# Moving sixteen gate projections from the delta-rule chain to between the attention steps of a hybrid decoder layer

## The chip, the cores and the metric

The kernel runs on all eight cores of one Trainium2 chip. Each core does its own share from its own inputs, with no traffic between cores. The metric is the device time of the slowest core, in microseconds (us).

## What is computed

One inference step of one layer, for a prompt of 1024 tokens and eight samples of four new tokens each:

```python
h = rmsnorm(x, norm_mix); proj = h @ w_in        # q/k/v of both branches, z, beta, decay, g_a, g_b
o_a = rmsnorm(gated_delta(...), onorm_a) * silu(z_a)
o_b = rmsnorm(softmax(q1 k1) v - lam * softmax(q2 k2) v, subln_b) * (1 - lam_init)
mixed = sigmoid(g_a) * (o_a @ w_branch[0]) + sigmoid(g_b) * (o_b @ w_branch[1])
x = x + mixed @ w_o
c_gate, c_val = causal_dwconv3(rmsnorm(x, norm_ffn) @ w_up) + b
x = x + (silu(c_gate) * c_val) @ w_down
```

The gates `g_a` and `g_b` have 1024 columns each. They are needed for the first time where `mixed` is formed, after both branches.

## The kernel before

Each core owns 128 tokens of the prompt (with a halo of 2, and its 4 sample tokens: `WN` = 134 columns). It computes keys and values for the whole prefix, and everything after that for its own columns only. Everything is float32. The program is written by hand engine by engine: TensorE (PE), VectorE (DVE), ScalarE (ACT), GpSimd (POOL) and the DMA queue of SyncE (SP) each get a list of instructions in the order in which the code emits them, and semaphores tie the lists together. An engine that waits holds back all that stands behind the wait in its list. There are four stages:

1. **prefix** projects keys, values and decays of all 1024 tokens, and forms and inverts the small blocks of the delta rule.
2. **mixer** is the chain of the delta rule over tiles of 128 tokens. `mixer_steps` writes its order. For tile t the steps are `x` (L1205), `zul` (L1211, L1216), `v` of the tile before (L1265, L1266), `y` (L1223), `kn` (L1245), `z` (L1229), `s` of the tile before (L1296) and `w` (L1252). Between PE steps stand hand-offs to other engines: ACT copies `x`, `y`, `w` and `v` out of their banks (L1337, L1342, L1347), DVE writes `zul`, `kn`, `z` and the state update after `s` (L1414 to L1451). `nqb` and `nqa` (L1196) are norms of the queries.
3. **attention** takes four heads with two softmax maps each. `attention_steps` writes its order: `hs`, `ss` are the scores of halo and sample tokens; `sc{h}{m}` the scores of head h, map m (L1615 to L1618); DVE takes the maximum (L1733), ACT the Exp (L1671), DVE weighs and subtracts the maps into `pr` (L1764 to L1770); `pt{h}0/1` transposes `pr` (L1640), ACT copies it (L1695), `pv{h}` multiplies with the values (L1655 to L1659). `no0`, `no1` are the norms of the output. `early_branches` puts two half products of the next stage ahead of `pt30`.
4. **ffn** has branch products (`br`), `wo`, up and down projections.

The matrices of the projections `own0` to `own27`, of the branches and of the feed-forward arrive as windows of 512 KB in a ring of ten slots (`load_window`, L256); window i is loaded once window i - 10 has been multiplied. `multiply` (L268) does one window: 8 chunks, each matmul of 134 columns recorded as two instructions (x16). `own12` to `own27` are the sixteen gate projections. In `mixer_steps` the function `fill` puts one `own` behind `x` and one behind `kn` of each tile; they use PSUM banks 6 and 7 in turn (the last four bank 3). ACT takes each out of its bank with a Sigmoid of 128x134 into `k.sig` (L1322). In the attention bank 6 holds the outputs of heads 0 and 1, bank 7 those of heads 2 and 3 (`po`), and ACT copies them in `no0` and `no1` (L1701).

SP issues the loads of keys, values and bias for the attention (`load_attention`, L1463 to L1481) among the ring loads, behind window 33; POOL loads the cached keys and values (`load_cache`), the values into the place of `k.hw`, the normed input that the projections read, after `own27`.

Of the kernel before, what the change touches and what calls it, by code (L numbers as in the profile page):

```python
# [23 lines left out]
ACT = mybir.ActivationFunctionType  # L24
# [14 lines left out]
H = 4  # L39
# [4 lines left out]
TA = 4  # L44
# [982 lines left out]
def mixer_steps():  # L1027


    own = iter(range(8, N_WIN))  # L1030
    order = [f"own{i}" for i in range(8)]

    def fill():
        i = next(own, None)
        return [] if i is None else [f"own{i}"]

    for t in range(NT + 1):
        new, old, sample = t < NT, t >= 1, t == PT
        order += (fill() if t == NT else []) + [f"x{t}"] * new + (fill() if new else []) + [f"zul{t}"] * new + [f"v{t - 1}"] * old + (fill() if sample else [])
        order += ([f"y{t}", f"kn{t}"] + fill() if new else []) + [f"z{t}"] * (t < PT) + ["qs"] * (t == 1)  # L1040
        if t == PT - 2:
            order += ["qk"]
        order += [f"o{t - 1}"] * (t - 1 >= PT - 2) + [f"s{t - 1}"] * old + [f"w{t}"] * new + ["nqb"] * (t == 0) + ["nqa"] * (t == 2)
    return order + ["no"]


def mixer_stage(k):
# [13 lines left out]

    banks_of = {"own": lambda i: [6 + i % 2] if i < N_WIN - 4 else [3], "nqb": lambda i: [4, 5], "nqa": lambda i: [4, 5], "x": lambda i: [1], "zul": lambda i: [2, 3] if i < PT else [2],
                "y": lambda i: [1], "z": lambda i: [2], "kn": lambda i: [0], "w": lambda i: [0], "v": lambda i: [4], "s": lambda i: [5],
# [29 lines left out]
    rawq, accq = (sb(n, [P, H, HWN + TA - 1]) for n in ("rawq", "accq"))  # L1093
    vc = k.put("at_vc", [P, PAGES, W], k.m_hw)
    k.at_loaded = kT, v, v_new, kc, vc, bias, hbias, sbias, mask
# [10 lines left out]

    for i in range(N_WIN):
        b, n = use[f"own{i}"][0]
        k.block_done[i] = (done[b], n + 1)

    k.freed = {b: (free[b], k.bank_uses[b]) for b in range(6)} | {b: (o_moved, 1) for b in (6, 7)}
    k.oa_done = oa_done

    def took(eng, s, part=0):
# [20 lines left out]
    def _(sp):  # L1135
# [17 lines left out]
        sp.wait_ge(k.vst_out, 32 * (H + 1))  # L1153
        for i in range(FEW, N_WIN + RING):
            if i == N_WIN + RING - 4:

                read = lambda s: (done[use[s][0][0]], use[s][0][1] + 1)
                load_attention(k, sp, read(f"v{FIRST_TILES - 1}"), read(f"y{PT - 1}"), read(f"z{PT - 1}"))
            if i == FEW + 1:
                load_m(1)  # L1160
                sp.dma_start(Ss[:, :, :], d["state0"]).then_inc(state_in, 16)
            load_window(k, sp, i)
        sp.wait_ge(s_ready, NT)
        sp.dma_start(d["delta_own"], S[:, :, :]).then_inc(k.state_out, 16)
# [3 lines left out]
    @block.gpsimd  # L1168
    def _(pool):
        pool.wait_ge(*k.pe_projected)  # L1170
        pool.memset(U[:, :, :], 0.0).then_inc(cleared[1], 1)
        pool.wait_ge(*k.small_made)
        pool.memset(S[:, :, :], 0.0).then_inc(S_zero, 1)
        load_cache(k, pool, (sq_ready, 2), k.block_done[N_WIN - 1])

# [319 lines left out]
def attention_steps():  # L1495

    order = ["hs", "ss", "sc00", "ht", "sc01", "st"]
    for h in range(H):

        order += [f"sc{h + 1}0", f"sc{h + 1}1"] * (h + 1 < H) + [f"pt{h}0", f"pt{h}1"]  # L1500
        order += [f"pv{h - 1}"] * (1 <= h < H - 1)
    return order + [f"pv{H - 2}", "no0", f"pv{H - 1}", "no1"]


def attention_stage(k):
# [6 lines left out]
    before = dict(k.bank_uses)  # L1512
    use = uses_of(order, lambda s: banks_of[s] if s in banks_of else [2 * int(s[3])] if s[:2] == "sc" else [4 + int(s[3])] if s[:2] == "pt" else [], k.bank_uses)
    sem = lambda n: k.sem(f"at_{n}")
    done, free = k.bank_done, k.bank_free
    k_in, v_in, bias_in, mask_in, kc_in, vc_in = k.at_in
    (q_set, mask_set, chain, maxed, exped, weighed, edge_weighed, edge_ready, moved, halo_set,
     pv_done, sq_ready, ob_done) = (sem(n) for n in (
         "q_set", "mask_set", "chain", "max", "exp", "weighed", "edge_weighed", "edge", "moved",
         "halo_set", "pv", "sq", "ob"))  # L1520
    sb = k.area("at", k.m_x, k.m_free)
# [51 lines left out]
    def _(pe):  # L1573
# [10 lines left out]
        for s in order:  # L1584
# [81 lines left out]
    def _(act):  # L1666
# [10 lines left out]
        for s in order:  # L1677
# [12 lines left out]
            elif s[:2] == "pt":  # L1690
# [103 lines left out]
def ffn_stage(k):  # L1794
# [352 lines left out]
```

## Time and profile before

| what | value |
|---|---|
| runs, us | 714.38, 718.67, 771.6 (median 718.67) |
| the profiled execution, us | 718.26 |
| its span on the slowest core (core 2), us | 716.7 |
| spans of the eight cores, us | 703.0 to 716.7 |
| granted TensorE clock, mean of a core | 0.931 to 0.949 of full speed |
| busy share of the span | PE 86%, DVE 54%, ACT 31%, POOL 17% |

The span runs from the first to the last instruction of the slowest core; 1.56 us of the profiled execution lie around it. In times of the trace the chain of the mixer runs from about 362 to 493 us, the attention from 498 to 562 us. "Granted clock" is TensorE's clock as a share of full speed (2.4 GHz; 0.5 is the lower level of 1.2 GHz). A timeline row gives start, duration, engine, line, what is written and read, the number of instructions merged into it, and in brackets the idle time of the engine before it with the releaser.

### The profile page before, as it was taken

What the parts mean: (1) busy time and instruction counts of PE and PEld (TensorE: products, weight loads), DVE (VectorE), ACT (ScalarE), POOL (GpSimd) and SP (SyncE); (2) the same over time, 40 slices, a digit from 0 to 9 for tenths busy, and PEclk for the clock granted to TensorE, in tenths of its full rate; (3) what the DMA queues carried; (4) which work ended last, traced back from release to release, by engine and by line L of the source; (5) the groups of instructions that cost most, each with busy time, mean ns of one, the idle gap of its engine ahead of it and who ended that gap; (6) DMA issues with size and microseconds to landing.
All of it is one profiled execution on the core that took longest, in us unless ns stands there. A gap on an engine that the chain in (4) does not pass through costs nothing.

```text
span 716.7 us, 12298 instructions; the slowest of 8 cores (703.0 to 716.7 us)
## 1 busy us (share of the span) xinstructions
PE 614.2 (86%) x4249; PEld 562.2 (78%) x4249; DVE 386.1 (54%) x614; ACT 223.5 (31%) x495; POOL 120.7 (17%) x77
## 2 busy tenths in 40 slices
PE   1788896887989989986179899996989899999998
PEld 1488795776889978986168799983558889999998
DVE  0685499776554799943015543325464626666610
ACT  2534555342555513221024322112234113222200
POOL 0243122557452214130001000000000000000000
PEclk9989899797999999998689999996999999999999
DMA  7701030011113012478823222293000596888791
GB/s 178 208 30 32 28 104 30 0 60 64 59 59 89 31 64 67 150 244 241 296 68 103 75 91 89 67 334 135 0 1 1 154 310 217 281 289 286 263 302 56
DMA packets 49462, 92.39 MB, mean 129 GB/s; under 512 B 19773, under 2 KB 29549, under 8 KB 48890
## 3 DMA queue, kind: packets, MB, share of 16 engines
q1 hardware_dynamic: 39018, 85.56, 37.6%
q10 hardware_dynamic: 10064, 5.00, 2.3%
q0 software_dynamic: 320, 1.05, 0.5%
q8 instruction: 35, 0.57, 0.3%
q14 instruction: 25, 0.20, 0.1%
HBM read 81.71 MB, written 9.89 MB: 128 GB/s over the span
## 4 chain that ended last, share of the span: by engine, by line
PE 56%; DVE 20%; issue 7%; ACT 6%; DMA 6%; POOL 1%; ACTq 1%; SPq 1%; DVEq 0%; POOLq 0%
PE banks L268 27%; DMA mx_U<-inverses 4%; DVE px_acc L923 4%; PE banks L274 3%; PE banks L276 3%; PE banks L275 3%; DVE px_sq L929 2%; PE banks L1615 2%; DVE px_term L1007 2%; DMA xT<-in_xT 2%; PE banks L1296 1%; DVE hx L900 1%; DVE px_acc L921 1%; PE banks L1252 1%; PE banks L596 1%
## 5 line engine op out<-in xcount | busy, mean ns | idle before, releaser
L274 PE MATMUL banks<-k_hH,px_hi 128*128 128x344 f32 x384 | 132.0, 344 | 0.9 <-POOL px_lo L642 0.9
L275 PE MATMUL banks<-k_hL,px_hi 128*128 128x344 f32 x384 | 124.9, 325 | 0.0
L276 PE MATMUL banks<-k_hH,px_lo 128*128 128x344 f32 x384 | 124.8, 325 | 0.0
L268 PE MATMUL banks<-ff_hf,ring 128*128 128x134 f32 x704 | 81.2, 278 | 2.3 <-DVE ff_hf L1988 2.3
L268 PEld LDWEIGHTS banks<-ff_hf,ring 128*128 128x128 f32 x704 | 81.1, 189 | 2.4 <-issue 2.4
L274 PEld LDWEIGHTS banks<-k_hH,px_hi 128*128 128x128 f32 x384 | 75.0, 195 | 3.7 <-issue 3.0
L275 PEld LDWEIGHTS banks<-k_hL,px_hi 128*128 128x128 f32 x384 | 74.6, 194 | 2.5 <-issue 1.8
L276 PEld LDWEIGHTS banks<-k_hH,px_lo 128*128 128x128 f32 x384 | 74.1, 193 | 0.0
L268 PE MATMUL banks<-k_hw,ring 128*128 128x134 f32 (+1 forms) x448 | 59.7, 292 | 7.0 <-DMA ring<-in_w_win 7.0
L268 PEld LDWEIGHTS banks<-k_hw,ring 128*128 128x128 f32 x448 | 57.4, 202 | 7.5 <-issue 7.3
L642 POOL TENSOR_TENSOR px_lo<-k_raw_w,px_hi 128x1024 fp32r<-128x1024 f32 x16 | 46.1, 2884 | 80.8 <-ACT px_hi L726 80.6
L929 DVE RECIPROCAL px_sq<-px_sq 128x1032 f32<-128x1032 f32 x8 | 52.8, 6600 | 7.7 <-ACT px_sq L803 7.1
L923 DVE SCALAR_TENSOR_TENSOR px_acc<-px_raw,k_taps_a,px_acc 128x1031 f32<-128x1031 f32 x24 | 39.9, 1663 | 2.6
L268 PE MATMUL banks<-ff_u,ring 128*128 128x134 f32 x352 | 40.5, 277 | 0.0
L268 PEld LDWEIGHTS banks<-ff_u,ring 128*128 128x128 f32 x352 | 40.4, 189 | 0.0
L2002 DVE SCALAR_TENSOR_TENSOR ff_acc<-ff_raw,k_taps_f,ff_acc 128x134 f32<-128x134 f32 x88 | 31.5, 358 | 9.9 <-DVE ff_acc L2002 0.9
L1007 DVE TENSOR_TENSOR px_term<-px_inv,px_mblk 128x1 f32<-128x1 f32 (+30 forms) x31 | 31.5, 1017 | 5.7 <-DMA px_mblk<-m_rows 2.8
L1414 DVE COPY_PREDICATED mx_U<-k_const,banks 128x512 f32<-128x512 int32 x8 | 5.8, 725 | 47.1 <-PE banks L1211 47.1
L573 PE MATMUL banks<-x_sq,k_const 128*128 128x344 f32 x48 | 17.0, 519 | 15.0 <-ACT x_sq L704 15.0
L558 PE MATMUL banks<-px_sq,k_const 128*128 128x344 f32 x48 | 18.7, 535 | 12.8 <-ACT px_sq L697 8.7
L573 PEld LDWEIGHTS banks<-x_sq,k_const 128*128 128x128 f32 x48 | 10.4, 221 | 21.1 <-issue 17.6
L1205 PE MATMUL banks<-mx_U,mx_M 128*128 128x128 f32 x64 | 9.4, 295 | 18.5 <-DMA mx_U<-inverses 18.5
(320 smaller groups left out, 1002.6 us busy)
## 6 DMA issues: line engine op xcount, KB each, us to landing
ring<-in_w_win SPq DMA_DIRECT2D x88, 512.0 KB, 5.3
k_raw_w<-in_w_pre SPq DMA_DIRECT2D x17, 512.0 KB, 3.6
ring<-in_w_down SPq DMA_DIRECT2D x16, 512.0 KB, 5.3
xT<-in_xT SPq DMA_DIRECT2D x3, 1376.0 KB, 14.8
ring<-in_w_down SPq DMA_DIRECT2D x8, 384.0 KB, 4.7
keys<-px_kst SPq DMA_DIRECT2D x4, 516.0 KB, 2.7
at_kT<-keys SPq DMA_DIRECT2D x1, 2064.0 KB, 10.0
m_rows<-px_m ACTq DMA_DIRECT2D x8, 256.0 KB, 2.2
```

The lines of the kernel that those rows point to most:

```text
L268: ins = pe.matmul(out, k.ring[:, r, c * P:c * P + P], act(a), start=first and n == 0, stop=last and n == len(chunks) - 1)
L274: pe.matmul(out, w[0], a[0], start=start, stop=False)
L275: pe.matmul(out, w[0], a[1], start=False, stop=False)
L276: return pe.matmul(out, w[1], a[0], start=False, stop=stop)
L558: ins = pe.matmul(pj[u][:, b, 0:BW], k.c("ones" if q[:2] == "ka" else "ones64"), sq[sqs[q] % 2][:, b * BW:(b + 1) * BW], start=True, stop= ...
L573: ins = pe.matmul(pj[1][:, b, 0:BW], k.c("ones"), x_sq[:, c, thirds(b)], start=(c == 0), stop=(c == KC - 1))
L642: pool.tensor_tensor(lo[i % 2][:, :], k.raw_w[i % 2][:, :], hi[i % 2][:, :].bitcast(F32), ALU.subtract).then_inc(lo_ready, 1)
L923: ins = dve.scalar_tensor_tensor(A[:, 0:OUT], R[:, t:t + OUT], tap(t), A[:, 0:OUT], ALU.mult, ALU.add)
L929: dve.reciprocal(sq[q % 2][:, :], sq[q % 2][:, :]).then_inc(inverted, 1)
L1007: link(dve.tensor_tensor(term[:, 0:i, 0:i], above, repeat(mblk[:, i, 0:i], i), ALU.mult))
L1615: pe.matmul(out, qz[m][:, h * OWN:h * OWN + OWN], kT[:, h, c0:c0 + 512], start=True, stop=False)
L2002: link(dve.scalar_tensor_tensor(A, R[:, part, t:t + WN], tap(t), A, ALU.mult, ALU.add))
```

## The change

`own12` to `own27` leave the chain and are written among the attention steps: six of them around `hs`, `ss`, `sc00`, `ht` and `sc01`, then up to four in a head. There all sixteen use bank 7, one after the other. ACT copies each out of bank 7 into `k.sig` unchanged, and a single Sigmoid over all 2144 columns of `k.sig` (step `sig`) stands behind head 1's output. The attention output keeps bank 6 alone: heads 0 and 1 are copied out by a new step `ev`, and `pv2` waits for it. `br0` on DVE waits for the Sigmoid. SP issues ring windows up to 21 in the mixer, then `load_attention`, then the state outputs, then windows from 22. The cached values go to another place, free once `s8` is done.

```diff
+N_EARLY = 12
...
-    own = iter(range(8, N_WIN))
+    own = iter(range(8, N_EARLY))
...
-    banks_of = {"own": lambda i: [6 + i % 2] if i < N_WIN - 4 else [3], ...
+    banks_of = {"own": lambda i: [6 + i % 2], ...
...
-    vc = k.put("at_vc", [P, PAGES, W], k.m_hw)
+    vc = k.put("at_vc", [P, PAGES, W], k.m_xs + 12800)
...
-        for i in range(FEW, N_WIN + RING):
-            if i == N_WIN + RING - 4:
-
-                read = lambda s: (done[use[s][0][0]], use[s][0][1] + 1)
-                load_attention(k, sp, read(f"v{FIRST_TILES - 1}"), read(f"y{PT - 1}"), read(f"z{PT - 1}"))
+        for i in range(FEW, N_EARLY + RING):
...
+        load_attention(k, sp, read(f"v{FIRST_TILES - 1}"), read(f"y{PT - 1}"), read(f"z{PT - 1}"))
...
-        load_cache(k, pool, (sq_ready, 2), k.block_done[N_WIN - 1])
+        load_cache(k, pool, (sq_ready, 2), read(f"s{PT}"))
...
-    order = ["hs", "ss", "sc00", "ht", "sc01", "st"]
+    own = iter(range(N_EARLY, N_WIN))
+    fill = lambda: [f"own{i}" for i in [next(own, None)] if i is not None]
+    order = fill() + ["hs"] + fill() + ["ss"] + fill() + ["sc00"] + fill() + ["ht"] + fill() + ["sc01"] + fill() + ["st"]
     for h in range(H):
 
-        order += [f"sc{h + 1}0", f"sc{h + 1}1"] * (h + 1 < H) + [f"pt{h}0", f"pt{h}1"]
-        order += [f"pv{h - 1}"] * (1 <= h < H - 1)
+        if h + 1 < H:
+            order += [f"sc{h + 1}0"] + fill() + [f"sc{h + 1}1"] + fill()
+        order += [f"pt{h}0", f"pt{h}1"] + fill()
+        order += [f"pv{h - 1}"] * (1 <= h < H - 1) + fill()
+        order += ["ev", "sig"] * (h == H - 2)
...
-    pt, po = ([k.bank(b + m) for m in range(2)] for b in (4, 6))
+    pt, po = [k.bank(4 + m) for m in range(2)], k.bank(6)
...
+                if h == 2:
+                    pe.wait_ge(po_moved, 1)
...
+            elif s[:3] == "own":
+                dn = take(s)
+                i = int(s[3:])
+                multiply(k, pe, i, k.bank(7)[:, 0:WN], lambda c: k.hw[:, c, TA - 1:HWN], [(c, c) for c in range(KC)]).then_inc(dn, 1)
...
+            elif s[:3] == "own":
+                fr, _ = took(act, s)
+                act.activation(k.sig[:, int(s[3:]) - 12, :], k.bank(7)[:, 0:WN], ACT.Copy).then_inc(fr, 1)
+            elif s == "ev":
+                act.wait_ge(pv_done, 2)
+                act.activation(win(oraw, 0), po[:, 0:2 * WN], ACT.Copy).then_inc(po_moved, 1)
+            elif s == "sig":
+                act.wait_ge(*sig_moved)
+                act.activation(k.sig[:, N_EARLY - 12:, :], k.sig[:, N_EARLY - 12:, :], ACT.Sigmoid).then_inc(k.sig_ready, 1)
...
-        for i in range(N_WIN + RING, N_SLOTS):
+        for i in range(N_EARLY + RING, N_SLOTS):
...
+                if i == 0:
+                    dve.wait_ge(k.sig_ready, 1)
```

On PE, one tile of the chain stood like this before, from `y` of tile 5 to the first product of `v5` (`k_hw,ring` are gate projections):

```order
L1223 MATMUL banks<-mx_U,mx_M 64x64 x4
L1245 MATMUL banks<-k_const,k_kTa 128x128 x4
L268 MATMUL banks<-k_hw,ring 128x134 x8
L1229 MATMUL banks<-mx_xs,mx_L 64x64 x4
L1296 MATMUL banks<-mx_vn_146,mx_kd_142 128x128 x4
L1252 MATMUL banks<-mx_U,mx_kbg_141 128x128 x4
L1205 MATMUL banks<-mx_U,mx_M 128x128 x4
L268 MATMUL banks<-k_hw,ring 128x134 x8
L1211 MATMUL banks<-mx_xs,mx_L 128x128 x4
L1216 MATMUL banks<-mx_L,mx_xs 64x64 x4
L1265 MATMUL banks<-k_vb,mx_U 128x128
```

And so it stands in the changed kernel, whose lines are one higher here:

```order
L1224 MATMUL banks<-mx_U,mx_M 64x64 x4
L1246 MATMUL banks<-k_const,k_kTa 128x128 x4
L1230 MATMUL banks<-mx_xs,mx_L 64x64 x4
L1297 MATMUL banks<-mx_vn_146,mx_kd_142 128x128 x4
L1253 MATMUL banks<-mx_U,mx_kbg_141 128x128 x4
L1206 MATMUL banks<-mx_U,mx_M 128x128 x4
L1212 MATMUL banks<-mx_xs,mx_L 128x128 x4
L1217 MATMUL banks<-mx_L,mx_xs 64x64 x4
L1266 MATMUL banks<-k_vb,mx_U 128x128
```

Two projections of eight matmuls are gone from the tile; `z` follows `kn` at once, and `zul` follows `x`.

On PE in the attention before, the scores `sc11`, the transposes `pt00` and `pt01`, and the start of `sc20` (`at_qz` are the queries, `at_pr` the weighed probabilities):

```order
L1615 MATMUL banks<-at_kT,at_qz_191 128x512
L1618 MATMUL banks<-at_mask_r,at_ones_r 128x512
L1615 MATMUL banks<-at_kT,at_qz_191 128x512
L1617 MATMUL banks<-at_bias,k_const 128x256
L1618 MATMUL banks<-at_mask_r,at_ones_r 128x512
L1640 MATMUL banks<-k_const,at_pr 128x128 x8
L1615 MATMUL banks<-at_kT,at_qz_190 128x512
```

The same place now, from `own18` ahead of `sc11` to the start of `sc20`:

```order
L269 MATMUL banks<-k_hw,ring 128x134 x8
L1626 MATMUL banks<-at_kT,at_qz_191 128x512
L1629 MATMUL banks<-at_mask_r,at_ones_r 128x512
L1626 MATMUL banks<-at_kT,at_qz_191 128x512
L1628 MATMUL banks<-at_bias,k_const 128x256
L1629 MATMUL banks<-at_mask_r,at_ones_r 128x512
L269 MATMUL banks<-k_hw,ring 128x134 x8
L1651 MATMUL banks<-k_const,at_pr 128x128 x8
L269 MATMUL banks<-k_hw,ring 128x134 x16
L1626 MATMUL banks<-at_kT,at_qz_190 128x512
```

Four projections stand in this head, `own18` ahead of `sc11`, `own19` ahead of the transposes, and `own20` and `own21` back to back behind them.

On ACT, the list of the same head now (`at_e` are the two Exp of head 1, `at_prT` the copies of head 0, `sig` the copies of the projections):

```order
L1687 ACTIVATE at_e_168,at_sums<-banks,at_nmx 128x1024
L1716 ACTIVATE sig<-banks 128x134
L1687 ACTIVATE at_e_169,at_sums<-banks,at_nmx 128x1024
L1716 ACTIVATE sig<-banks 128x134
L1711 ACTIVATE at_prT_179<-banks 128x4x128 x2
L1716 ACTIVATE sig<-banks 128x134 x2
```

Before, two Exp stood here with two copies behind them; the copy of `own18` now stands behind the Exp of `sc10`, and that of `own19` behind the Exp of `sc11`.

## Rows read from the trace of the kernel before

**Rows 1.** Windows: start:end, length, busy us by engine, PEclk, DMA share, GB/s.

```profile
48.00:54.00 6.00, 4.71 (x30) 4.42 (x29) 3.90 (x5) 3.81 (x4) 3.87 (x2) 1.00 0.00 0
372.00:378.00 6.00, 4.97 (x42) 4.65 (x40) 0.68 (x2) 3.09 (x6) 0.00 (x0) 1.00 0.29 90
426.30:438.10 11.80, 11.80 (x109) 11.23 (x109) 4.13 (x7) 2.73 (x6) 0.00 (x0) 1.00 0.30 90
498.30:562.40 64.10, 57.32 (x279) 39.32 (x279) 35.38 (x60) 21.28 (x36) 0.72 (x4) 0.92 0.00 1
```

**Rows 2.** Timeline of PE, tile 5 of the chain: start, duration.

```profile
428.13 1.06 PE L1205 MATMUL banks<-mx_U,mx_M 128*128 128x128 f32 x8
429.02 1.99 PE L268 MATMUL banks<-k_hw,ring 128*128 128x134 f32 x16
430.86 1.05 PE L1211 MATMUL banks<-mx_xs,mx_L 128*128 128x128 f32 x8
...
432.44 0.49 PE L1265 MATMUL banks<-k_vb,mx_U 128*128 128x128 f32 x2
...
434.43 0.68 PE L1223 MATMUL banks<-mx_U,mx_M 64*64 64x64 f32 x8
...
437.45 0.68 PE L1229 MATMUL banks<-mx_xs,mx_L 64*64 64x64 f32 x8
...
439.05 1.09 PE L1252 MATMUL banks<-mx_U,mx_kbg 128*128 128x128 f32 x8
```

**Rows 3.** Timeline of ACT in the chain: copies, a Silu, a Sigmoid.

```profile
377.77 0.60 ACT L1337 ACTIVATE mx_xs<-banks 128x512 f32<-128x512 f32 x1 [0.21 <-ACT mx_rb L1329]
...
386.77 0.63 ACT L1368 ACTIVATE mx_qT<-mx_accq 128x520 f32<-128x520 f32 x1
...
429.29 0.60 ACT L1337 ACTIVATE mx_xs<-banks 128x512 f32<-128x512 f32 x1 [0.30 <-PE banks L1205]
431.12 0.28 ACT L1322 ACTIVATE sig<-banks 128x134 f32<-128x134 f32 x1 [1.23 <-PE banks L268]
...
435.41 0.38 ACT L1337 ACTIVATE mx_xs<-banks 64x256 f32<-64x256 f32 x1 [0.21 <-ACT mx_vn L1347]
```

**Rows 4.** Timeline of PE, two waits of the chain, then `w7` and `v8`.

```profile
373.38 1.13 PE L1252 MATMUL banks<-mx_U,mx_kbg 128*128 128x128 f32 x8 [1.03 <-DVEq L1424]
...
378.70 1.13 PE L1211 MATMUL banks<-mx_xs,mx_L 128*128 128x128 f32 x8 [0.57 <-ACTq L1339]
...
466.64 1.06 PE L1252 MATMUL banks<-mx_U,mx_kbg 128*128 128x128 f32 x8
...
482.28 0.38 PE L1265 MATMUL banks<-k_vb,mx_U 4*4 4x128 f32 x2
```

**Rows 5.** Timeline of DVE in the chain: `z` of tile 0, `kn` of tile 5.

```profile
372.45 0.42 DVE L1422 COPY mx_U<-banks 64x256 f32<-64x256 f32 x1 [1.15 <-PE banks L1229]
...
436.40 0.68 DVE L1434 TENSOR_TENSOR mx_kd<-banks,k_ekd 128x512 f32<-128x512 f32 x1
```

**Rows 6.** Timeline of PE in the attention: `hs`, `sc00`, `sc01`, `sc10`, `sc20`, `sc30`, `pt30`.

```profile
498.31 5.33 PE L1593 MATMUL banks<-at_kT,at_qh 128*128 128x512 f32 x8 [5.00 <-DVE at_mask_r L1725]
...
511.58 1.75 PE L1615 MATMUL banks<-at_kT,at_qz 128*128 128x512 f32 x2 [1.66 <-ACTq L1674]
...
516.57 1.12 PE L1615 MATMUL banks<-at_kT,at_qz 128*128 128x512 f32 x2
...
519.65 1.12 PE L1615 MATMUL banks<-at_kT,at_qz 128*128 128x512 f32 x2
...
528.68 1.78 PE L1615 MATMUL banks<-at_kT,at_qz 128*128 128x512 f32 x2 [2.23 <-ACTq L1674]
...
539.07 1.13 PE L1615 MATMUL banks<-at_kT,at_qz 128*128 128x512 f32 x2
...
550.64 1.06 PE L1640 MATMUL banks<-k_const,at_pr 128*128 128x128 f32 x8 [0.73 <-DVE at_pr L1770]
```

**Rows 7.** Timeline of ACT in the attention: the table load, the Exp of `sc01`.

```profile
508.85 1.28 ACT L1671 ACT_TABLE_LOAD   x1 [14.97 <-DVE at_nmx L1734]
...
521.14 1.11 ACT L1671 ACTIVATE at_e<-banks,at_nmx 128x1024 f32<-128x1024 f32 x1 [2.14 <-DVE at_nmx L1734]
```

More of the change, by code:

```diff
@@ L1059, in mixer_stage @@
     HP = P // 2
-    banks_of = {"own": lambda i: [6 + i % 2] if i < N_WIN - 4 else [3], "nqb": lambda i: [4, 5], "nqa": lambda i: [4, 5], "x": lambda i: [1], "zul": lambda i: [2, 3] if i < PT else [2],
+    banks_of = {"own": lambda i: [6 + i % 2], "nqb": lambda i: [4, 5], "nqa": lambda i: [4, 5], "x": lambda i: [1], "zul": lambda i: [2, 3] if i < PT else [2],
                 "y": lambda i: [1], "z": lambda i: [2], "kn": lambda i: [0], "w": lambda i: [0], "v": lambda i: [4], "s": lambda i: [5],
@@ L1105, in mixer_stage @@
     block = k.program
-    for i in range(N_WIN):
+    for i in range(N_EARLY):
         b, n = use[f"own{i}"][0]
@@ L1112, in mixer_stage @@
     k.oa_done = oa_done
+    read = lambda s: (done[use[s][0][0]], use[s][0][1] + 1)
     def took(eng, s, part=0):
@@ L1512, in attention_stage @@
     before = dict(k.bank_uses)
-    use = uses_of(order, lambda s: banks_of[s] if s in banks_of else [2 * int(s[3])] if s[:2] == "sc" else [4 + int(s[3])] if s[:2] == "pt" else [], k.bank_uses)
+    use = uses_of(order, lambda s: banks_of[s] if s in banks_of else [2 * int(s[3])] if s[:2] == "sc" else [4 + int(s[3])] if s[:2] == "pt" else [7] if s[:3] == "own" else [], k.bank_uses)
     sem = lambda n: k.sem(f"at_{n}")
@@ L1517, in attention_stage @@
     (q_set, mask_set, chain, maxed, exped, weighed, edge_weighed, edge_ready, moved, halo_set,
-     pv_done, sq_ready, ob_done) = (sem(n) for n in (
+     pv_done, po_moved, sq_ready, ob_done) = (sem(n) for n in (
          "q_set", "mask_set", "chain", "max", "exp", "weighed", "edge_weighed", "edge", "moved",
-         "halo_set", "pv", "sq", "ob"))
+         "halo_set", "pv", "po_moved", "sq", "ob"))
+    k.sig_ready = sem("sig")
     sb = k.area("at", k.m_x, k.m_free)
@@ L1549, in attention_stage @@
     freed = k.freed
+    sig_moved = (free[7], k.bank_uses[7])
     count = lambda b: (free[b], k.bank_uses[b])
-    k.freed = {0: count(0), 1: count(0), 2: count(2), 3: count(2), 4: count(4), 5: count(5), 6: (moved, 2 * H + 1), 7: (moved, 2 * H + 2)}
+    k.freed = {0: count(0), 1: count(0), 2: count(2), 3: count(2), 4: count(4), 5: count(5), 6: (po_moved, 2), 7: count(7)}
     k.ob_done = ob_done
+    for i in range(N_EARLY, N_WIN):
+        b, n = use[f"own{i}"][0]
+        k.block_done[i] = (done[b], n + 1)
     def took(eng, s, part=0):
@@ L1644, in _ @@
                 if h == 0:
-                    for b in (6, 7):
-                        pe.wait_ge(*freed[b])
+                    pe.wait_ge(*freed[6])
                     pe.wait_ge(v_in, 32)
@@ L1654, in _ @@
                 for c in range(PT):
-                    pe.matmul(po[h // 2][:, o:o + HALO + OWN], v[:, c, f], prT[h % 2][:, c, :], start=(c == 0), stop=(c == PT - 1))
-                out = po[h // 2][:, o + HALO + OWN:o + WN]
+                    pe.matmul(po[:, o:o + HALO + OWN], v[:, c, f], prT[h % 2][:, c, :], start=(c == 0), stop=(c == PT - 1))
+                out = po[:, o + HALO + OWN:o + WN]
                 for g in range(PAGES):
@@ L1659, in _ @@
                 pe.matmul(out, v_new[0:QN, f], sTq[:, h, :], start=False, stop=True).then_inc(pv_done, 1)
-            else:
+            elif s[:3] == "own":
+                dn = take(s)
+                i = int(s[3:])
+                multiply(k, pe, i, k.bank(7)[:, 0:WN], lambda c: k.hw[:, c, TA - 1:HWN], [(c, c) for c in range(KC)]).then_inc(dn, 1)
+            elif s[:2] == "no":
                 g = int(s[2])
@@ L1697, in _ @@
                 act.sem_inc(moved, 1)
+            elif s[:3] == "own":
[7 more added lines that the diff above has]
+                act.activation(k.sig[:, N_EARLY - 12:, :], k.sig[:, N_EARLY - 12:, :], ACT.Sigmoid).then_inc(k.sig_ready, 1)
             elif s[:2] == "no":
                 g = int(s[2])
-                act.wait_ge(pv_done, 2 * g + 2)
-                act.activation(win(oraw, g), po[g][:, 0:2 * WN], ACT.Copy).then_inc(moved, 1)
-                act.wait_ge(moved, 2 * H + 1 + g)
+                if g:
+                    act.wait_ge(pv_done, 2 * g + 2)
+                    act.activation(win(oraw, g), po[:, 0:2 * WN], ACT.Copy).then_inc(po_moved, 1)
+                act.wait_ge(po_moved, g + 1)
                 act.activation(win(sq, g), win(oraw, g), ACT.Square).then_inc(sq_ready, 1)
```

## The prediction

> **What bounds the kernel now.** I read the windows first. In tile 5 of the chain PE is busy for 11.80 of 11.80 us at clock 1.00, with DVE at 4.13 and ACT at 2.73 [rows 1]: the chain is bound by PE's own list, and every instruction in it counts. The attention is another case: PE is busy for 57.32 of 64.10 us, but at a mean clock of 0.92, so a part of this busy time is matmuls at 1.2 GHz, and the timeline shows waits on ACT and DVE of 1.66, 2.23 and 0.73 us in it and one of 5.00 us ahead of it [rows 1, 6]. So the change takes work from a stage that is full and gives it to one that has gaps. Two questions decide: how much of the removed time the chain gives back as bare waits, and how much of the added time falls into gaps.
>
> **The chain.** A projection holds PE for 430.86 - 429.02 = 1.84 us [rows 2]. Sixteen are 29.4 us. They also cover hand-offs, which I now work out for a tile without them, step by step.
>
> - `x` to `zul`: before 1.84 + 0.89 = 2.73 us. ACT's copy starts 429.29 - 428.13 = 1.16 after `x` [rows 2, 3]; `zul` can start 378.70 - 377.77 = 0.93 after the copy's start [rows 3, 4]. That is 2.09: only 0.64 is saved.
> - `zul` to `y`: 434.43 - 430.86 = 3.57 both times [rows 2], since `v` of the tile before covers DVE's two copies.
> - `y` to `w`: before 439.05 - 434.43 = 4.62. Now `z` waits for ACT's copy of `y`, which starts 435.41 - 434.43 = 0.98 after `y`, takes 0.38, and needs the 0.33 that 0.93 - 0.60 leaves as hand-off: `z` at 1.69 instead of 3.02. But `w` needs DVE's copy of `z`, and DVE is in `kn` until 436.40 + 0.68 = 2.65 after `y` [rows 5]. The copy takes 0.42 and PE follows 373.38 - 372.87 = 0.51 later [rows 4, 5]: `w` at 3.58. Saved 1.04.
> - `w` to the next `x`: 0.92, as before.
>
> A tile takes 2.09 + 3.57 + 3.58 + 0.92 = 10.16 instead of 11.84 us, so 1.68 of 3.68 us are saved; DVE and ACT have taken PE's place. This holds for tiles 2, 4 and 5. In tile 3 the norm of the queries holds `zul` and `y` on ACT and DVE whatever PE does, and 1.04 is left. In tiles 6 and 7 other PE work (`qk`, `o6`) stands between `z` and `w` and covers DVE, so `z`'s whole 1.33 counts, with 0.64: 1.97 each. Sum: 3 x 1.68 + 1.04 + 2 x 1.97 = 10.0.
>
> The last four projections stand between `w7` and `v8`, 482.28 - 466.64 = 15.64 us [rows 4], with 4 x 1.9 = 7.6 us of them. A product handed over ACT costs 1.16 + 0.60 + 0.33 = 2.09 from start to start, and PE's own step covers about 1. Three such places come bare (`w7` to `v7`, `v7` to `o7`, `w8` to `v8`), 0.8, 0.9 and 0.6: 2.3 us. Saved 5.3. **Chain: -15.3 us**, estimated from these rows. Bounds: at most the 29.4 us, if the waits were covered after all; at least about 10, if each of the nine tiles loses another 0.6 to hand-offs.
>
> **The attention.** `own12` fills the 5.00 us in which PE waits for DVE ahead of `hs` [rows 6]; even at the lower clock it takes 2 x 1.84 = 3.7, so it is free. The other fifteen are 27.6 us. What they cost beside this comes from the single bank: an `own` waits until ACT has copied the one before it, and that copy stands behind an Exp. From the end of a score to the `own` behind its Exp: maximum and Exp start 521.14 - 519.38 = 1.76 after the score's end (519.38 is `sc10`'s start less 0.27 for `st`), the Exp with its accumulator 1.20 [rows 6, 7], a gap of 0.21, the copy 0.28 [rows 3], 0.33 to PE: 3.78 us. Times from `hs`:
>
> - To `sc10`, before 519.65 - 498.31 = 21.34. `hs`'s Exp let `sc00` start at 13.27 [rows 6]. Now `own14` needs `own13`'s copy behind that Exp, 13.27 + 0.5 = 13.8, and takes 1.84: `sc00` at 15.6. It runs at full clock then: `sc01` shows 519.65 - 516.57 = 3.08 with `st`, against 4.99 for `sc00` with `ht`, so 2.8 alone: ends 18.4. `own16` waits for `sc00`'s Exp: 18.4 + 3.78 = 22.2; with `own16`, `sc01`, `own17` and `st` `sc10` starts at 28.9, +7.6. Before, `sc01` ran under that Exp. Against this stands the clock: `hs` began at 1.2 GHz after the 5 us gap (0.67 us an instruction [rows 6], where `sc10` shows 1.12 for two). With `own12` just before it I give it back 1.9. Sum +5.7.
> - Head 0, `sc10` to `sc20`, before 9.03, with 2.23 idle, 6.8 of work. Now 6.8 + 4 x 1.84 = 14.2, and three waits on bank 7: 0.3 (`own19`, behind the Exp of `sc10`, itself behind DVE's weighing), 0.7 (`own20`, 3.78 after `sc11`'s end with 3.1 of it covered) and 0.8 (`own21`, directly behind `own20`: 0.2 + 0.28 + 0.33): 16.0. +6.9.
> - Head 1, `sc20` to `sc30`, before 539.07 - 528.68 = 10.39, of which 1.6 are `sc20` at the lower clock (1.78 against 1.12 for the first pair, twice, and the rest of the score). Now 8.8 + 7.36 + 1.0 (`own24`): 17.2. +6.8.
> - From `sc30` to the end: two projections, 3.7, less the 0.73 of idle ahead of `pt30` which they fill; and the Sigmoid. A table load is 1.28 [rows 7]; from 0.28 for 134 columns and 0.63 for 520 [rows 3] a column is 0.9 ns, so 2144 take 2.1: 3.4 us, in which ACT was idle for about 2 while DVE weighs head 3. The copies of `pt3` come 1.3 later, and `pv3` with them. +4.3.
>
> **Attention: +23.7 us.** Bounds: fifteen projections less all gaps (2.23 + 1.66 + 0.73, and some 5 of low clock) give +15 to +18; a further 0.5 at each of ten waits +29.
>
> **What costs nothing.** Ring windows 22 to 37, 8 MB, now load during the attention's 88 us, where the DMA share is 0.00; the chain moved 90 GB/s beside a full PE with no wait [rows 1]. A window is loaded ten projections ahead of its use. If this cover went (a late 22 to 27), a window is some 5 us late once. `load_attention` follows `y7` at once, 31 us ahead of `hs` by the sum of the steps above and those behind `v8`. The cached values load behind `s8`, over 50 us ahead of `pv0`. The wait of `pv2` for `ev` is covered, as ACT passes `ev` before the Sigmoid.
>
> **Sum.** 718.26 - 15.3 + 23.7 = 726.7 us for an execution like the profiled one, which is itself 0.4 under the median of the runs. I take 726.
>
> **A rule against the change.** A chain with small gaps could lose its clock. The trace: PE busy for 4.71 of 6.00 us and for 4.97 of 6.00, the second in this chain, at clock 1.00 [rows 1]. A chain tile would be busy for 11.80 - 3.68 = 8.1 of 10.16, the same share. The Trainium skill, "TensorE: Matmul & The Clock Gate", section "A second HAM failure mode: psum-queue depth-cycling", says that frequent short idles between groups of matmuls that cycle through PSUM banks can make the clock swing between its two levels. By that rule the chain would fall to rival 3; the trace so far speaks against it.
>
> **Rivals.**
> 1. *The attention absorbs more.* The waits on bank 7 hide under matmuls and the clock holds at 1.00: +16 instead of +23.7, time 719. For it: the 0.92 clock. Against: the Exp chain is serial by the list. Chance 0.22.
> 2. *The chain gives all back that was taken.* -27, with the attention as forecast: 715; both rivals together 707. For it: PE is full now. Against: rows 2 to 5, where DVE ends `kn` 2.65 after `y`. The change would then do what it seems to. Chance 0.08.
> 3. *The chain loses its clock* (slower). Gaps of about 1.2 and 0.6 us in every tile; at 1.2 GHz its 8.1 us of matmuls double and a tile takes 16 to 18, some 7 more. It decides from the second such tile: 726 + 7 = 733 with one, 740 with two, over 760 if all go. For it: `sc00` and `sc20` ran at the lower level after waits of 1.66 and 2.23 [rows 6]. Against: the two windows above. Chance 0.12.
> 4. *The attention is more serial than I count*: one late ring window or a 0.5 more at each wait, 732. Chance 0.10.
>
> The forecast has the remaining 0.48, with a range of its own of 720 to 732. About 2% of the time (14.4 us, so under 704 or over 733) is what a measurement of this kernel can tell from no change. Under 704 lies only a small part of rival 2, 0.04. Over 733 lie rival 3 and a little of rival 4: 0.15. Within: 0.81. The range 713 to 738 takes in rivals 1 and 4, most of 2 and the start of 3.
>
> **What the changed profile would show.** Right: tiles of the chain 10.0 to 10.4 us long, with PE waiting for ACT ahead of `zul` and for DVE ahead of `w`; clock 1.00 there; `w7` to `v8` about 10.3; from `hs` to the first product with `ob` 86 to 90 us; waits of projections on ACT's copy; the Sigmoid near 2.1 us behind a table load, with `pv3` held by it; `hs` shorter than before by 1 to 3 us. Wrong: chain tiles under 9.5 (rival 2), an attention under 82 us (rival 1), clock under 0.9 in the chain (rival 3), or PE waiting for `ring` in the attention (rival 4).

## The result and the profile after

The changed kernel is slower: the ratio to the kernel before is 1.0214, 95% interval 1.0165 to 1.0263, which on 718 us is +15 us (about 733; forecast 726, range 713 to 738). The rise is about twice the 8 us of the forecast. Some executions of either kernel run several per cent longer, with the cores of one die at a lower clock; the ratios here and below leave these out. The profiled execution took 735.14 us with a span of 733.6 us on the slowest core (core 7), spans of 724.0 to 733.6 us and clocks of 0.926 to 0.944.

The timelines of the eight cores, cut at the starts of `x2`, `hs` and the first waited-for product with `ob`, show where the time went. Mean of the cores, in brackets the smallest and the largest, us:

| kernel | `x2` to `hs` | `hs` to `ob` | `ob` to the end |
|---|---|---|---|
| before | 110.1 (109.2 to 111.0) | 64.0 (63.8 to 64.4) | 154.5 (154.3 to 155.9) |
| changed | 100.8 (97.6 to 103.4) | 87.8 (86.5 to 89.5) | 155.7 (154.4 to 156.0) |
| change | -9.3 | +23.8 | +1.2 |

The sum is +15.7. The forecast had -15.3, +23.7 and 0. Ahead of `x2` both kernels do the same work, and there the cores of one execution part by 14 us before (`x2` starts at 375.1 to 389.0) and by 7 us now (380.4 to 387.3), 1.9 us later in the mean. I put this down to that spread and compare stages, not spans.

A tile of the chain first. In the timeline of PE on core 7, the rows of `zul`, `y`, `z`, `w` and the next `x` of tile 3 and of tile 5 answer to [rows 2, 4]; `kn` and `s` stand with tile 3:

```profile
401.17 1.13 PE L1212 MATMUL banks<-mx_xs,mx_L 128*128 128x128 f32 x8 [2.26 <-ACTq L1340]
...
406.74 0.65 PE L1224 MATMUL banks<-mx_U,mx_M 64*64 64x64 f32 x8 [1.85 <-DVEq L1420]
407.32 1.11 PE L1246 MATMUL banks<-k_const,k_kTa 128*128 128x128 f32 x4
408.36 1.11 PE L1230 MATMUL banks<-mx_xs,mx_L 64*64 64x64 f32 x8
409.40 2.07 PE L1297 MATMUL banks<-mx_vn,mx_kd 128*128 128x128 f32 x8
411.27 1.91 PE L1253 MATMUL banks<-mx_U,mx_kbg 128*128 128x128 f32 x8
412.98 1.61 PE L1206 MATMUL banks<-mx_U,mx_M 128*128 128x128 f32 x8
...
423.93 1.06 PE L1206 MATMUL banks<-mx_U,mx_M 128*128 128x128 f32 x8
426.02 1.13 PE L1212 MATMUL banks<-mx_xs,mx_L 128*128 128x128 f32 x8 [1.03 <-ACTq L1340]
...
429.66 0.68 PE L1224 MATMUL banks<-mx_U,mx_M 64*64 64x64 f32 x8
...
431.35 0.65 PE L1230 MATMUL banks<-mx_xs,mx_L 64*64 64x64 f32 x8 [0.43 <-ACTq L1340]
...
433.36 1.13 PE L1253 MATMUL banks<-mx_U,mx_kbg 128*128 128x128 f32 x8 [0.27 <-DVEq L1425]
434.32 1.06 PE L1206 MATMUL banks<-mx_U,mx_M 128*128 128x128 f32 x8
```

Tile 5 shows the forecast hand-offs one by one: `x` to `zul` 2.09 us, as worked out; `z` 1.69 after `y`, as worked out; `w` 3.70 after `y` against 3.58. It takes 10.39 us instead of 11.84. Tile 3 is another matter. Behind the two waits of 2.26 and 1.85 us, four transposes take 1.11 us where tile 5 has 0.66, and `s` 2.07 where 1.16 is usual: the clock has fallen. The windows of this core name the stretches:

```profile
398.00:407.00 9.00, 4.88 (x46) 4.37 (x45) 5.88 (x5) 3.20 (x5) 0.00 (x0) 1.00 0.01 2
407.00:413.00 6.00, 6.00 (x36) 5.48 (x35) 3.02 (x5) 0.38 (x1) 0.00 (x0) 0.52 0.00 0
455.00:466.00 11.00, 10.37 (x66) 9.81 (x66) 2.12 (x5) 0.85 (x2) 0.00 (x0) 0.53 0.84 275
472.00:492.00 20.00, 17.11 (x59) 12.11 (x58) 8.43 (x20) 3.17 (x7) 2.02 (x4) 0.50 0.26 81
```

PE was busy for 4.88 of 9.00 us at clock 1.00, and then ran at 1.2 GHz (0.52) for the next six. In tile 7 it falls among the products of two columns of `o6`, behind a wait of 0.43 us, and it is low again behind `v8`. The windows of core 6, the fastest from `x2` to `hs`, are the counterpart:

```profile
407.00:413.00 6.00, 4.35 (x37) 3.99 (x38) 3.07 (x5) 1.19 (x2) 0.00 (x0) 1.00 0.00 0
455.00:466.00 11.00, 9.52 (x86) 7.83 (x85) 4.28 (x9) 1.38 (x3) 0.00 (x0) 0.92 0.82 294
472.00:492.00 20.00, 17.70 (x69) 12.61 (x70) 13.28 (x24) 2.77 (x7) 2.03 (x4) 0.78 0.25 82
```

From `v8` to `hs` the clock was low in the kernel before too: 0.59 to 0.69 on its eight cores, 0.52 to 0.62 now, and this stretch grew from 16.7 to 18.3 us in the mean. The window from `v8` to `hs`, on core 2 before, then on core 7 now:

```profile
482.28:498.31 16.03, 9.57 (x46) 5.94 (x45) 6.58 (x16) 4.45 (x8) 2.03 (x4) 0.68 0.50 182
```

```profile
471.19:489.75 18.56, 15.67 (x61) 11.23 (x61) 6.58 (x16) 3.17 (x7) 2.02 (x4) 0.53 0.21 62
```

Over the whole of `x2` to `hs` the clock is 0.83 to 0.91, against 0.93 to 0.96 before. Tile 3 takes 13.51 us on core 4 and 13.52 on core 6, and 14.73 to 15.42 on the other six, which run the same list.

The attention, in the timeline of PE on core 7 (`hs`, then the waits on bank 7, then `ob`); it answers to [rows 6]:

```profile
489.75 5.10 PE L1604 MATMUL banks<-at_kT,at_qh 128*128 128x512 f32 x8 [1.43 <-DVE at_mask_r L1751]
...
503.20 2.07 PE L269 MATMUL banks<-k_hw,ring 128*128 128x134 f32 x16 [0.23 <-ACT sig L1716]
...
511.51 2.07 PE L269 MATMUL banks<-k_hw,ring 128*128 128x134 f32 x16 [1.27 <-ACT sig L1716]
...
525.94 2.07 PE L269 MATMUL banks<-k_hw,ring 128*128 128x134 f32 x16 [0.41 <-ACT sig L1716]
...
529.24 2.07 PE L269 MATMUL banks<-k_hw,ring 128*128 128x134 f32 x16 [0.36 <-ACT sig L1716]
...
531.94 2.07 PE L269 MATMUL banks<-k_hw,ring 128*128 128x134 f32 x16 [0.63 <-ACT sig L1716]
...
544.75 2.07 PE L269 MATMUL banks<-k_hw,ring 128*128 128x134 f32 x16 [1.00 <-ACT sig L1716]
...
577.66 2.56 PE L269 MATMUL banks<-k_ob,ring 128*128 128x134 f32 x20 [0.97 <-DVE k_ob L1817]
```

Six projections (`own14`, `own16`, `own19`, `own20`, `own21`, `own24`) wait for ACT's copy of the one before, 3.90 us in sum. No projection waits for the ring. `hs` is no shorter here: 5.10 us against 5.33, as `own12` ahead of it ran at the lower clock itself (3.78 us against 2). On cores 1 and 6 `hs` took 3.67 us, and these two have the shortest `hs` to `ob`, 86.5 us. The Sigmoid stands in ACT's timeline:

```profile
564.00 1.28 ACT L1722 ACT_TABLE_LOAD   x1
565.29 1.99 ACT L1722 ACTIVATE sig<-sig 128x2144 f32<-128x2144 f32 x1
567.19 0.58 ACT L1711 ACTIVATE at_prT<-banks 128x512 f32<-128x512 f32 x1
```

Head 3's first copy waits for it, as forecast.

### The profile page after: what moved, and what is told of

It reads as the page before. It is cut to its first block, busy times and chain, and to the rows that moved or that the text cites. A ratio compares the mean times of both kernels' runs of the same rounds, so it can differ in the third digit from the quotient of the medians.

```text
span 733.6 us, 12299 instructions; the slowest of 8 cores (724.0 to 733.6 us)
## 1 busy us (share of the span) xinstructions
PE 625.3 (85%) x4249; PEld 573.4 (78%) x4249; DVE 386.4 (53%) x614; ACT 222.7 (30%) x494; POOL 121.0 (16%) x77
## 4 chain that ended last, share of the span: by engine, by line
PE 57%; DVE 19%; issue 8%; ACT 7%; DMA 6%; POOL 1%; SPq 1%; DVEq 0%; ACTq 0%; POOLq 0%
PE banks L269 26%; DMA mx_U<-inverses 4%; DVE px_acc L924 4%; PE banks L275 3%; PE banks L277 3%; PE banks L276 3%; DVE px_sq L930 2%; PE banks L1626 2%; DVE px_term L1008 2%; PE banks L1253 1%; DVE hx L901 1%; DMA xT<-in_xT 1%; PE banks L1297 1%; DVE px_acc L922 1%; PE banks L1266 1%
## 5 line engine op out<-in xcount | busy, mean ns | idle before, releaser
L269 PE MATMUL banks<-ff_hf,ring 128*128 128x134 f32 x704 | 82.8, 281 | 2.3 <-DVE ff_hf L2016 2.3
L269 PEld LDWEIGHTS banks<-ff_hf,ring 128*128 128x128 f32 x704 | 82.7, 193 | 2.4 <-issue 2.4
L269 PE MATMUL banks<-k_hw,ring 128*128 128x134 f32 (+1 forms) x448 | 61.1, 295 | 16.1 <-DMA ring<-in_w_win 12.1
L269 PEld LDWEIGHTS banks<-k_hw,ring 128*128 128x128 f32 x448 | 58.9, 204 | 18.6 <-issue 17.9
L1759 DVE TENSOR_REDUCE at_mx<-banks 128x1 f32<-128x1024 f32 (+1 forms) x9 | 10.9, 1208 | 30.3 <-PE banks L1629 27.5
```

The costliest lines, as they stand in the source:

```text
L269: ins = pe.matmul(out, k.ring[:, r, c * P:c * P + P], act(a), start=first and n == 0, stop=last and n == len(chunks) - 1)
```

## Experiments

The runs below were spread over several chips; each ratio is to runs of the kernel before on the same chip. Stages are of one execution of each, and comparing them from chip to chip rests on PE's list being the same.

**Two banks for the projections.** Does the single bank cost what its waits show?

```diff
-    ... else [7] if s[:3] == "own" else [], k.bank_uses)
+    ... else [7 - (int(s[3:]) % 2 if int(s[3:]) < 25 else 0)] if s[:3] == "own" else [], k.bank_uses)
...
-                    pe.wait_ge(*freed[6])
+                    pe.wait_ge(*own_moved[0])
```

> The changed kernel with own12 to own24 in banks 7 and 6 in turn (own25 to own27 stay in bank 7, since bank 6 holds the attention's output from pv0 on). Theory (the single bank costs part of the attention's growth): the waits of PE on ACT's copy ahead of own14, own16, own19, own20, own21 and own24, 0.23 + 1.27 + 0.41 + 0.36 + 0.63 + 1.00 = 3.9 us in the profile of the changed kernel, go; from hs to the first product with ob 84 us instead of 87.9, and the time falls by about 4 us. Rival (the scores are bound by DVE and ACT, so that PE only waits elsewhere): 87 to 88 us and no change of time.

`hs` to `ob` fell to 81.9 us (81.4 to 83.1) from 87.8, the ratio to 1.0110 (1.0052 to 1.0167); I had expected 84 us. `x2` to `hs` stayed at 100.3. On none of its cores does a projection of the attention wait any more; this one is `own16` on core 7:

```profile
501.33 2.10 PE L269 MATMUL banks<-k_hw,ring 128*128 128x134 f32 x16
```

Between the quickest cores (86.48 and 81.44) the gain is 5.0 us, 1.1 more than the six waits. A projection behind a wait keeps PE 0.08 us longer (2.07 against 1.99), which makes 0.5 of it; the rest is open. What stays, 81.4 us, is PE's own work with three short waits at the end (0.58, 1.15 and 0.97 us).

**Extra matmuls in the chain's waits.** They have no use but to keep PE at work.

```diff
+            pad = PADS.get(s, 0)
...
+                for _ in range(pad):
+                    pe.matmul(B[7 if t < PT - 1 and s != "x7" else 3][:, 256:256 + WN], ident, k.hw[:, 0, TA - 1:HWN], start=True, stop=True)
```

> The changed kernel with extra matmuls of 134 columns on PE, whose result nobody reads, in the waits of the chain (4 ahead of zul in tiles 2, 4, 5, 6, one or two ahead of z, 9 and 8 in the two long waits of tile 3, 2 to 4 ahead of v8 and o8). No result of the kernel is changed. Theory (the chain saves 6 to 12 us instead of the 15.3 forecast because TensorE's clock falls to 1.2 GHz behind its waits): the clock stays at 1.00 from tile 2 to w8, tile 3 takes 13.5 us on all cores instead of 13.5 to 15.4, and from x2 to hs 95 to 98 us instead of 97.6 to 103.4; time 3 to 6 us shorter. Rival (the waits themselves were under-counted): the same 97.6 to 103.4, or longer by what the extra matmuls take, up to 4 us.

`x2` to `hs` took 95.5 us (94.5 to 96.7) against 100.8, though PE does more. Tile 3 took 13.53 or 13.54 us on all eight cores. The windows of core 7:

```profile
398.00:413.00 15.00, 14.00 (x122) 12.67 (x120) 8.98 (x10) 3.23 (x7) 0.00 (x0) 1.00 0.00 1
453.00:466.00 13.00, 12.33 (x110) 10.06 (x110) 4.52 (x9) 1.38 (x3) 0.00 (x0) 1.00 0.89 309
```

The clock stays at 1.00 where it had been 0.52 and 0.53. It did not do so everywhere: from `w7` to `v8` four cores had 0.86 to 0.93, and from `v8` to `hs` all had 0.67 to 0.88. The ratio was 1.0161 (1.0132 to 1.0191). So 5.3 us came back with the clock, and the 95.5 us that remain are 14.6 under the kernel before, where the prediction's sum says 15.3. One part of this is not the change's own loss: from `v8` to `hs` this kernel takes 15.5 us, less than the 16.7 of the kernel before with its low clock, while its extra matmuls lengthen the stretch from `x7` to `w7` (11.2 us at best, against 10.8). The traces of the changed kernel give the split another way. Each tile, `x7` to `w7` and `w7` to `v8` taken on the core that was quickest there, with the 16.7 us of before behind `v8`, make 95.7 us.

**Both, with more matmuls ahead of `hs` and behind `n2`.**

> The changed kernel with all sixteen moved, with banks 7 and 6 in turn and the extra matmuls in the waits of the chain, ahead of hs and behind n2. Theory (clock and single bank are the two costs over the plain exchange): x2 to hs 94 to 96 us, hs to ob 80 to 82, ob to the end 154.3; together 4 to 7 us under the kernel with two banks alone, and within 3 us of the kernel before, since the chain then saves 15 and the attention costs 17. Rival (other costs remain): over 1% above the kernel before.

The ratio was 1.0028 (1.0005 to 1.0051), as expected within 3 us of the kernel before: the whole move, mended, is no gain. `hs` to `ob` was 81.4 us on every core. `x2` to `hs` was 95.2 to 95.6 us on four cores and 97.6 to 100.6 on the others, although all had the extra matmuls: the two slowest show clock 0.57 from `v8` to `hs`. So the filling holds the clock often, not always. On this chip all kernels spent 170 to 173 us from `ob` to the end, so the part behind `n2` can't be read here.

**Copies and one Sigmoid, nothing moved.**

```diff
-                    act.activation(k.sig[:, t - 12, :], bank[:, 0:WN], ACT.Sigmoid).then_inc(fr, 1)
+                    act.activation(k.sig[:, t - 12, :], bank[:, 0:WN], ACT.Copy).then_inc(k.sig_copied, 1)
...
+        order += ["sig"] * (h == H - 2)
```

> The kernel before, all projections in the chain, with copies in place of its sixteen Sigmoids and one Sigmoid over 2144 columns in the attention behind the copies of head 2. Theory: chain unchanged, since PE sets it; the Sigmoid with its table load (1.28 + 2.0 us) holds the copies of head 3's transposes and costs the attention 1 to 1.5 us; time 1 to 1.5 us over the kernel before. Rival (Sigmoids in the chain cost something there, by their two table loads of 1.28): chain 1 to 2 us shorter, time the same.

Ratio 1.0053 (1.0036 to 1.0071), `x2` to `hs` 110.4 (before 110.1), `hs` to `ob` 65.1 (before 64.0). In the stages the theory holds: 1.1 us in the attention, nothing back in the chain. The time does not: 0.5% is 3.8 us, where it says 1 to 1.5. From `ob` to the end it spent 155.8 us on all eight cores, 1.3 more than the mean before, which neither theory had foreseen; with the 0.2 of the chain that makes 2.6 of the 3.8.

**Four moved.** Only as many projections as there are idle places.

```diff
-N_EARLY = 12
+N_EARLY = 24
...
+    order = ["own24", "hs", "ss", "own25", "sc00", "ht", "sc01", "st"]
...
+            order += [f"sc{h + 1}0", f"sc{h + 1}1"]
+        order += [f"pt{h}0", f"pt{h}1"] + ["own26"] * (h == 0)
+        order += [f"pv{h - 1}"] * (1 <= h < H - 1) + ["own27"] * (h == H - 2)
```

> Only own24 to own27 are moved: ahead of hs, ahead of sc00, behind pt01 and ahead of the early branch products, which are the four idle places of the attention before; own12 to own23 stay in the chain with their Sigmoids. Theory (a projection costs 0.6 to 1.0 us in a tile of the chain, about 1.6 in a full attention, and nothing in an idle place): x2 to hs about 5 us shorter than before less up to 3 for the clock, hs to ob 64 to 65 us, time 2 to 5 us under the kernel before. Rival (any move costs in the attention what it saves in the chain): within 1 us of the kernel before.

`x2` to `hs` 106.4 us (-3.7), `hs` to `ob` 60.3 (59.9 to 61.6), which is 3.7 under the kernel before although four projections were added; the 64 to 65 that I had expected was wrong. Its runs gave no interval. In the timeline of PE on core 7, `own25`, `sc00`, `own26` and `sc20`:

```profile
502.67 2.08 PE L269 MATMUL banks<-k_hw,ring 128*128 128x134 f32 x16
504.58 1.02 PE L1624 MATMUL banks<-at_kT,at_qz 128*128 128x512 f32 x2
...
517.53 1.99 PE L269 MATMUL banks<-k_hw,ring 128*128 128x134 f32 x16
519.93 1.10 PE L1624 MATMUL banks<-at_kT,at_qz 128*128 128x512 f32 x2 [0.40 <-ACTq L1688]
```

`sc00` and `sc20` begin with 1.02 and 1.10 us instead of 1.75 and 1.78 [rows 6]: full clock.

> The kernel with four projections moved once more, for an interval: 6 to 9 us (0.9 to 1.3%) under the kernel before, hs to ob 60 to 61.5 us.

The second time it gave the interval: 0.9899 (0.9863 to 0.9935), with 106.6 and 60.9 us (59.9 to 63.0 by core).

**Nothing moved, extra matmuls in the attention's waits.** Is the gain of the four moved the clock's?

> The kernel before with nothing moved, and extra matmuls whose result nobody reads in the attention's waits: 12 ahead of hs, 6 ahead of sc00, 8 ahead of sc20 (and the cached values in the place that the change gives them, since the projections' input is read later). Theory (the attention of the kernel with four moved is 4 us shorter because its clock holds, not because of what is moved): hs to ob 60 to 61 us instead of 64. Rival (the gain comes from the order): 64 us as before.

`hs` to `ob` 59.1 us on all eight cores (59.0 to 59.1), ratio 0.9929 (0.9903 to 0.9954). Its timeline of PE on core 7, `hs`, the filling, and `sc00`:

```profile
493.84 3.67 PE L1598 MATMUL banks<-at_kT,at_qh 128*128 128x512 f32 x8
...
503.65 1.64 PE L1589 MATMUL banks<-k_hw,k_const 128*128 128x134 f32 x12
505.46 1.10 PE L1620 MATMUL banks<-at_kT,at_qz 128*128 128x512 f32 x2 [0.17 <-issue]
```

With the order unchanged and work added, the attention lost 4.9 us: this was the price of the lower clock, and the rival is out.

**Filling behind the four moved.** Two forms, with and without extra matmuls ahead of `hs`.

> The kernel with four projections moved, and extra matmuls whose result nobody reads in the waits behind w7 (3 ahead of zul8, 3 ahead of v8, 4 ahead of o8, 2 ahead of no), 9 behind own24 ahead of hs, and 8 behind n2 in the feed-forward stage. Theory (the clock is lost behind waits of PE, and a matmul that does nothing holds it): x2 to hs 102 to 104 us instead of 106 to 107, hs to ob 58 to 59 instead of 60, ob to the end 154.3 or less instead of 155.8; about 6 us under the four moved alone. Rival (the waits are too short or too many for it): nothing changes, or each stage is longer by the extra matmuls, 1 to 3 us.

Ratio 0.9830 (0.9782 to 0.9877). `hs` to `ob` 60.0 us on all cores, but `x2` to `hs` 103.1 to 104.4 on five cores and 107.0 to 107.1 on three. It ran on the same chip as the second run of the four moved: 721.8 us in the mean of three executions, all of them under the shortest of nine of the four moved (723.5 to 733.6, mean 726.8). So here the filling is shown to gain some 5 us.

> The kernel with four projections moved and extra matmuls behind w7 alone (3 ahead of zul8, 3 ahead of v8, 4 ahead of o8), none ahead of hs. Theory (the extra matmuls behind own24 ran at 1.2 GHz on half of the cores and delayed hs there; without them the tail only gains): x2 to hs 102 to 104 us on all cores, where the four moved alone show 105.8 to 107. Rival (the clock in the tail depends on something else): 103 to 107 by core as with the extra matmuls ahead of hs.

103.1 us on three cores, 104.3 to 104.7 on four, and still 107.0 on one. The theory misses and the rival's 103 to 107 by core came: the filling behind `w7` gains 2.1 to 2.3 us in the mean, it doesn't hold the clock on every core, and the matmuls ahead of `hs` are not to blame for that. Without them `hs` to `ob` was 61.3 to 61.5 us on six cores, where the form with them had 60.0 on all. What else sets the clock in the tail is open. No interval came of this run, and its last stage is not read.

**Behind `n2`.** The changed kernel's 1.2 us in the last stage:

> The kernel before with 8 extra matmuls of 128 columns behind n2 in the feed-forward stage, where PE waits 2.26 us; their result is overwritten. Theory (in the changed kernel seven cores of eight spend 1.5 us more from ob to the end because the clock falls behind that wait): ob to the end 154.3 us on every core of a chip on which the kernel before shows that. Rival (another cause): 154.3 on some cores, 155.9 on others.

154.3 to 154.4 us on all eight cores. Ratio 1.0025 (0.9993 to 1.0056), no change, since the kernel before loses its clock there on one core in eight only; for the same reason this run alone says little of the cause. Two windows of 16 us on core 7 over the place behind `n2`, first of the changed kernel, then of this one:

```profile
600.00:616.00 16.00, 13.74 (x104) 13.57 (x103) 6.61 (x21) 4.03 (x15) 0.00 (x0) 0.89 0.56 186
```

```profile
584.00:600.00 16.00, 15.53 (x133) 15.36 (x132) 7.92 (x25) 4.42 (x18) 0.00 (x0) 1.00 0.72 234
```

**The version that I took the runs to point to.** Four moved, filling behind `w7` and behind `n2`.

> The version that the runs point to: own24 to own27 moved to the idle places of the attention, extra matmuls in the waits behind w7, and 8 behind n2. x2 to hs 103 to 105 us, hs to ob 60 to 61.5, ob to the end 154.3: 8 to 11 us (1.1 to 1.5%) under the kernel before. Rival (the extra matmuls are worth nothing in time): as the four moved alone, 1.0% under it.

Ratio 0.9881 (0.9843 to 0.9919): 1.2% under the kernel before and, by the two ratios, 3.3% under the changed one. `x2` to `hs` 104.8, `hs` to `ob` 61.3, `ob` to the end 154.3 (154.3 to 154.4). Over the four moved alone the filling gained 1.5 us in the last stage and 1.5 to 1.8 in the chain, and nothing in the attention (59.9 to 63.0 by core). Since the two were not timed on one chip, that this form is better than the four moved alone isn't shown. The form with nine more matmuls ahead of `hs` had the better ratio (0.9830), the attention at 60.0 us on every core and the comparison on one chip; the runs point to that one rather than to this.

## Why the prediction was right or wrong

- **Direction: right. The rate of exchange: too kind to the chain.** It said that the chain gives back about half of what is taken out, 15.3 of 29.4 us, and that the attention pays 23.7. The chain gave back a third, and half only with the clock held. The hand-offs themselves were read well: a steady tile was forecast at 10.16 us and took 10.39 to 10.44 on every core that kept its clock; tile 2 at 11.7, took 11.49; tile 3 at 12.95, took 13.5 at its best, since ACT and DVE hold it longer than I allowed; tile 6 at 12.0, took 12.05 on seven cores and 13.68 on one. `w7` to `v8` was forecast at 10.3 and took that on one core alone (10.34), 10.6 on two and 12.1 to 12.4 on five.
- **The chain's term, -15.3 us: wrong in size.** It was -9.3. With the clock held it was -14.6, so 5.3 of the missing 6.0 are put down to the clock. By the quickest stretches of the changed kernel, 95.7 us with the kernel before's 16.7 behind `v8`, it is 5.1, and 0.9 are hand-offs, 0.6 of that in tile 3. By place the 6.0 are 2.5 up to `x7`, most of it tile 3, 0.7 from there to `w7`, 1.2 to `v8` and 1.6 to `hs`. The step that failed is the weighing under "A rule against the change": I took two stretches with PE busy for 79% and 83% at clock 1.00 as a proof that the chain would hold. They spoke for steady tiles, and these held: tile 5 took 10.4 us on all eight cores. They did not speak for tile 3, where 4.1 of 9.0 us were waits, nor for the tail. Those places stood in the trace: I had worked out that tile 3 waits and saves only 1.04 us, and counted no price for what the waits do to the clock; and from `v8` to `hs` the clock of the kernel before was at 0.59 to 0.69 already. The Trainium skill, "TensorE: Matmul & The Clock Gate", section "A second HAM failure mode: psum-queue depth-cycling", says that frequent micro-idles between groups of matmuls made the clock swing between its levels. The trace agrees in part: it swung in tile 3 and in the tail, and on core 7 it held through the waits of 0.27 to 1.03 us of tiles 4 to 6.
- **Rival 3** was drawn as all or nothing from the second tile on, and had a chance of 0.12. What came was a part of it: tile 3 on six cores of eight, tile 6 on one, and the tail on all, where the clock fell further than before. By the prediction's own sign, a clock under 0.9 in the chain, it did come, with 0.83 to 0.88 on seven cores and 0.91 on one, and the measured 733 is what it gave for one tile lost. The forecast had given itself 720 to 732; the time lies in the stated 713 to 738 because that took in the rivals too.
- **The attention, +23.7: right, by parts that partly cancel.** On core 7: to `sc10` +7.1 (forecast +5.7), since `own12` took its filling at 1.2 GHz and `hs` stayed slow; head 0 +6.6 (+6.9); head 1 +6.9 (+6.8); the end +3.2 (+4.3), since ACT reached the Sigmoid earlier than I had it. That the sum fits to 0.1 us is in part luck. The waits on bank 7 were 2.40 us in the heads, forecast 2.8, and 1.50 ahead of them.
- **"What costs nothing"** held for ring, cache loads, `ev` and `load_attention`. It left out the last stage, whose wait of 2.26 us behind `n2` now came with a lower clock on seven cores of eight: +1.2. With two banks, and with the chain filled, it was three of eight, so this term isn't firmly the change's.
- **Rival 1** did not come: 87.8 us. With no wait on a bank left and the clock at 1.00 the attention takes 81.4 us, +17.4 where the rival has +16.

## What to carry to other kernels

Work that fills the waits of a chain is cheap there: a projection cost the chain 0.6 us of its 1.84 (9.3 us for sixteen), 0.9 with the clock held, and the attention 1.1 us with two banks and the clock at 1.00 (17.4 for sixteen), 1.5 as it was changed. Move only as much as there are idle places, one piece into each, and give what stands close together two banks. Before a filler is taken out, look at the places with the longest waits beside it and price what they do to the clock; before one is put in, look for matmuls at the start of a stage that take clearly longer than the same ones later, as `sc00` did with 1.75 us against 1.12.

## What was not expected of the hardware

- Cores that run the same list part ways at the same place: tile 3 took 13.51 us on one core and 15.42 on another, in one execution.
- Matmuls without use paid for themselves: 26 in the attention made it 4.9 us shorter. In the tail they did so on some cores and left others as they were.
- The wait behind `n2` costs clock on some cores and not on others, with the same list there and the same wait of 2.26 us. About 155.8 us instead of 154.3 showed on one core of eight before, on seven in the changed kernel, on three with two banks and on three with the chain filled, on all eight with four moved and with copies in the chain, and on none of the sixteen cores of the two kernels filled there. What sets this is open.
- On one chip all kernels spent 170 to 173 us in the last stage instead of 154 to 156, with PE full; this window of the four moved shows the clock at 0.84:

```profile
600.00:630.00 30.00, 30.00 (x227) 30.00 (x226) 19.38 (x65) 7.95 (x49) 0.00 (x0) 0.84 0.80 253
```
